# Token-major outputs on 32-column tiles in the HGRN heads of a float32 two-block layer

## The edit

The output of a head is computed with tokens on the partitions. Each 32-token chunk writes its own 32 partitions of the bank, with AT or QDEC as the 32-column stationary operand and VG or the state as the 128-column moving one. The square sum becomes a reduction along the free axis on VectorE, the logarithm and exponential act on 128x4 values, and the scaled output is turned back by four transposes. The copy of the output on ScalarE and the product with ones on TensorE are gone. The states are issued ahead of the forget line (which moves behind the fourth state) and of `KG`; the gate's silu moves beside that of q, and a table load is placed ahead of the square. Some semaphores are merged.

```diff
                 if o is not None:
                     for t in range(TT):
-                        pe.matmul(PB[6][:, t * P:(t + 1) * P], VG[:, t, :], AT[:, t, :], start=True, stop=False)
+                        for b in range(P // HC):
+                            pe.matmul(PB[6][b * HC:(b + 1) * HC, t * P:(t + 1) * P], AT[:, t, b * HC:(b + 1) * HC],
+                                      VG[:, t, :], start=True, stop=(t + b == 0))
                         for b in range(P // HC):
                             c_ = t * (P // HC) + b
                             if c_:
                                 pe.wait_ge(g_st, o * (NC - 1) + c_)
-                                mm = pe.matmul(PB[6][:, c_ * HC:(c_ + 1) * HC], ST[:, c_, :],
-                                               QDEC[:, c_ * HC:(c_ + 1) * HC], start=False,
-                                               stop=(b == P // HC - 1))
+                                mm = pe.matmul(PB[6][b * HC:(b + 1) * HC, t * P:(t + 1) * P],
+                                               QDEC[:, c_ * HC:(c_ + 1) * HC], ST[:, c_, :], start=False, stop=True)
                     mm.then_inc(g_out, 1)
...
-                def square_sum():
-                    pe.wait_ge(g_sq, o + 1)
-                    pe.matmul(PB[7][:, :], ONES[:, :], OSQ[:, :], start=True, stop=True).then_inc(g_ss, 1)
...
+                if n is not None and o is not None:
+                    job(G0 + 3, n * 4, free["g"], n * 4 + 4)
+                if o is not None:
+                    pe.wait_ge(g_tok, o + 1)
+                    for t in range(TT):
+                        mm = pe.transpose(PB[6][:, t * P:(t + 1) * P], OTK[:, t, :], IDENT[:, :])
+                    mm.then_inc(g_tr, 1)
+                if n is not None and o is not None:
+                    turn_values(n)
...
@@ scalar
                     if o is not None:
                         high(G0 + 3, n * 4)
+                if o is not None:
+                    act.wait_ge(free["g"], o * 4 + 6)
+                    act.activation(GG[:, :], TG[3][:, :], ACT.Silu).then_inc(g_gate, 1)
+                if n is not None:
                     act.wait_ge(free["g"], n * 4 + 4)
                     act.activation(QG[:, :], TG[1][:, :], ACT.Silu).then_inc(g_sig, 1)
...
+                act.preload_act_table_set("natural_log_exp_and_others")
                 if o is not None:
                     act.wait_ge(g_out, o + 1)
-                    if not second:
-                        act.wait_ge(act_lo, 8 * USE["hgrn_o"] + o)
-                    act.activation(OG[:, :], PB[6][:, :], ACT.Copy)
-                    act.activation(OSQ[:, :], PB[6][:, :], ACT.Square)
-                    act.drain()
-                    act.sem_inc(g_sq, 1)
+                    act.activation(OSQ[:, :], PB[6][:, :], ACT.Square).then_inc(g_sq, 1)
...
-                    act.wait_ge(g_ss, o + 1)
-                    act.activation(OSD[:, :], PB[7][:, :], ACT.Ln, scale=1.0 / P, bias=CST[:, 3:4])
+                    act.wait_ge(g_ms, o + 1)
+                    act.activation(RSQ, MSQ, ACT.Ln, scale=1.0 / P, bias=CST[:, 3:4])
                     act.drain()
-                    act.activation(OSD[:, :], OSD[:, :], ACT.Exp, scale=-0.5).then_inc(g_sd, 1)
-                    act.wait_ge(free["g"], o * 4 + 6)
-                    act.activation(GG[:, :], TG[3][:, :], ACT.Silu).then_inc(g_gate, 1)
+                    act.activation(RSQ, RSQ, ACT.Exp, scale=-0.5).then_inc(g_sd, 1)
...
@@ vector
+                    if not second:
+                        low_of_output(o - 1)
...
+                def forget():
+
                     dve.wait_ge(g_sig, n * 2 + 1)
                     dve.tensor_scalar(FG[:, :], FG[:, :], LBH[:, 1:2], LBH[:, 0:1], MUL, ADD)
                     after(g_f)
-                    dve.tensor_scalar(KG[:, :], FG[:, :], -1.0, 1.0, MUL, ADD)
+
+                if n is not None and o is None:
+                    forget()
                 if o is not None:
-                    if not second:
-                        low_of_output(o - 1)
                     dve.wait_ge(g_inc, o + 1)
                     for k in range(T // HC - 1):
+                        if k == 4 and n is not None:
+                            forget()
...
                 if n is not None:
+                    dve.tensor_scalar(KG[:, :], FG[:, :], -1.0, 1.0, MUL, ADD)
                     dve.wait_ge(g_ln, n + 1)
...
                     after(g_diff)
+                if o is not None:
+                    dve.wait_ge(g_sq, o + 1)
+                    dve.tensor_reduce(MSQ, OSQ[:, :].rearrange("p (t d) -> p t d", t=TT), AX, ADD).then_inc(g_ms, 1)
+                if n is not None:
                     dve.wait_ge(g_exp, n + 1)
...
                 if o is not None:
                     dve.wait_ge(g_sd, o + 1)
-                    stt(OG[:, :], OG[:, :], col("o_norm"), OSD[:, :], MUL, MUL)
-                    dve.drain()
+                    tt(OTK[:, :, :], PB[6][:, :].rearrange("p (t d) -> p t d", t=TT), bc(RSQ, P), MUL)\
+                        .then_inc(g_tok, 1)
                     dve.wait_ge(g_gate, o + 1)
-                    tt(OG[:, :], OG[:, :], GG[:, :], MUL)
+                    dve.wait_ge(g_tr, o + 1)
+                    stt(OG[:, :], PB[6][:, :], col("o_norm"), GG[:, :], MUL, MUL)
                     after(g_fin)
```

More of the change, by code:

```diff
@@ L194, in block_kernel @@
         OSQ = at("hg_out_sq", 190, [P, T])
-        OSD = at("hg_out_dev", 192, [P, T])
+        OTK = at("hg_out_tok", 192, [P, TT, P])
+        MSQ, RSQ = SMALL[:, 48:48 + TT], SMALL[:, 52:52 + TT]
         VF = at("hg_v_feature", 194, [P, T])
@@ L313, in block_kernel @@
         v_turned = sem("v_turned")
-        v_gelu, v_ms, v_sd, v_ready = sem("v_gelu"), sem("v_ms"), sem("v_sd"), sem("v_ready")
+        v_gelu, v_ms, v_ready = sem("v_gelu"), sem("v_ms"), sem("v_ready")
         wsp_t, wsp_r, sp_done, u_ready, oa_ready = (sem("wsp_t"), sem("wsp_r"), sem("sp_done"), sem("u_ready"),
@@ L322, in block_kernel @@
         decay_ready, kn_read = sem("decay_ready"), sem("kn_read")
-        kk_sq, kk_ss, rk_ready, rk_done, bulk_ready = (sem("kk_sq"), sem("kk_ss"),
-                                                              sem("rk_ready"), sem("rk_done"), sem("bulk_ready"))
+        sums_ready, kk_ss, rk_done, bulk_ready = (sem("sums_ready"), sem("kk_ss"),
+                                                              sem("rk_done"), sem("bulk_ready"))
         gn_act = sem("gn_act")
@@ L348, in block_kernel @@
         g_vt, g_vc = sem("g_vt"), sem("g_vc")
-        g_sig, g_gate, g_f, g_ln, g_diff, g_exp, g_ops, g_sc, g_at, g_kt, g_inc, g_st, g_out, g_sq, g_ss, g_sd, g_fin = (
+        g_sig, g_gate, g_f, g_ln, g_diff, g_exp, g_ops, g_sc, g_at, g_kt, g_inc, g_st, g_out, g_sq, g_ms, g_sd, g_fin = (
             sem("g_" + n) for n in ("sig", "gate", "f", "ln", "diff", "exp", "ops", "sc", "at", "kt", "inc", "st", "out",
-                                    "sq", "ss", "sd", "fin"))
+                                    "sq", "ms", "sd", "fin"))
+        g_tok, g_tr = sem("g_tok"), sem("g_tr")
         half_done = sem("half_done")
@@ L734, in job @@
             def job(c0, r, fr, n, kt=8, m=P, hi=AH, lo=AL, k0=0, ready=None, bank=None,
-                    spare=None, amid=None):
+                    spare=None):
                 s = c0 % 2
@@ L747, in job @@
                                        start=(k == 0 and n_ == 0), stop=(k == kt - 1 and n_ == 2))
-                    if k == 2 and amid:
-                        amid()
                 mm.then_inc(job_done, 1)
@@ L873, in key_norm @@
                 pe.wait_ge(lr_sig, 3)
-                pe.wait_ge(kk_sq, 1)
+                pe.wait_ge(sums_ready, 1)
                 for j in range(JA):
@@ L887, in bonus_sum @@
             def bonus_sum():
-                pe.wait_ge(rk_ready, 1)
+                pe.wait_ge(sums_ready, 2)
                 pe.wait_ge(lr_sig, 2 * JA)
@@ L1352, in hgrn @@
                     job(G0 + 5, 0, free["g"], 6)
-                    turn_values(0, None)
+                    turn_values(0)
                     job(G0 + 6, 0, free["g"], 6)
@@ L1400, in hgrn, with turn_values @@
                 else:
-                    part(W0 + 1, (free["go"], 2), "hgrn_o", 0, 2, HH, HL)
-                def square_sum():
-                    pe.wait_ge(g_sq, o + 1)
-                    pe.matmul(PB[7][:, :], ONES[:, :], OSQ[:, :], start=True, stop=True).then_inc(g_ss, 1)
[L1406 to L1413, removed]
-                        if not second:
[L1415 to L1419, removed]
+                    part(W0 + 1, (free["go"], 2), "hgrn_o", 0, 4, HH, HL)
+                if n is not None and o is not None:
[7 more added lines that the diff above has]
+                    turn_values(n)
+            def turn_values(n):
                 pe.wait_ge(free["g"], n * 4 + 5)
@@ L1527, in _ @@
```

(18 more changed lines are left out.)

## What the kernel has to compute

```python
proj = h @ w_in
q_x, f_x, i_x, g_x = jnp.split(proj, [HK, 2 * HK, 2 * HK + HV], axis=-1)
f = lb + (1.0 - lb) * jax.nn.sigmoid(f_x)
q = heads(jax.nn.silu(q_x)); k = heads(1.0 - f); log_f = heads(jnp.log(f)); v = heads(i_x)
b = jnp.cumsum(log_f, axis=3)                    # within a chunk
q_rel = q * jnp.exp(b - b_ref); k_rel = k * jnp.exp(b_ref - b)
a = jnp.where(causal, einsum('bhncd,bhnsd->bhncs', q_rel, k_rel), 0.0)
o_intra = einsum('bhncs,bhnse->bhnce', a, v)
q_dec = q * jnp.exp(b); k_dec = k * jnp.exp(b_last - b)
# over the 16 chunks:  o_inter = q_dec @ state;  state = exp(b_last) * state + k_dec^T v
o = rms_norm(o_intra + o_inter, o_norm) * jax.nn.silu(g_x)
return o @ w_o
```

## Where the time went without the edit

| what | us |
|---|---|
| timed runs, median of 3 | 1760.75 (1758.5 to 1773.18) |
| span of the profiled execution | 1764.1 |
| PE busy | 1648.9 (93%) |
| DVE busy | 843.9 (48%) |
| ACT busy | 750.5 (43%) |
| POOL busy | 647.9 (37%) |
| one turn of the HGRN loop (L1379 starts at 1228.38 and at 1258.86) | 30.5 |

### Its profile

One profiled execution on the slowest core, in us unless ns is written; L12 is line 12 of the kernel. 1 busy time (PEld: TensorE's weight loads), 2 busy tenths in 40 slices (PEclk: granted clock), 3 DMA queues, 4 the chain that ended last, 5 costly groups with the idle time before them and its releaser, 6 DMA issues.

```text
span 1764.1 us, 28709 instructions
## 1 busy us (share of the span) xinstructions
PE 1648.9 (93%) x10394; PEld 1339.2 (76%) x10394; DVE 843.9 (48%) x1461; ACT 750.5 (43%) x1160; POOL 647.9 (37%) x374
## 2 busy tenths in 40 slices
PE   5999989988889999999999999899999999999996
PEld 4787668856666668878888887788878878888885
DVE  6555768856765645522121245565663532111125
ACT  2333334343744445524142347676764622223231
POOL 4454310004421125634444454233334544444440
PEclk9999999989899999999999999899999999999997
DMA  8622210003111123232333332122222223333331
GB/s 287 203 84 72 72 37 4 4 18 86 53 48 34 30 70 84 84 95 84 104 88 106 91 101 60 48 61 70 71 77 82 57 85 95 96 94 99 92 104 52
DMA packets 250959, 140.35 MB, mean 80 GB/s; under 512 B 10121, under 2 KB 242656, under 8 KB 250864
## 3 DMA queue, kind: packets, MB, share of 16 engines
q1 hardware_dynamic: 249552, 137.12, 26.7%
q0 software_dynamic: 1008, 1.66, 0.3%
q10 hardware_dynamic: 304, 0.26, 0.0%
HBM read 136.93 MB, written 2.10 MB: 79 GB/s over the span
## 4 chain that ended last, share of the span: by engine, by line
issue 40%; PE 24%; POOL 11%; DVE 11%; ACT 5%; DVEq 4%; DMA 2%; ACTq 1%; POOLq 1%; SPq 1%
PE bank L746 13%; POOL w_low L555 10%; DVE hg_state L2062 2%; DVE bank L2059 2%; PE bank L797 2%; PE bank L1035 1%; DVEq L2489 1%; DMA x_tok<-in_x 1%; DVE hg_k_dec L2059 1%; PE bank L1197 1%; PE bank L1196 1%; PE bank L1224 1%; DVEq L2802 1%; SPq L439 1%; ACTq L2008 1%
## 5 line engine op out<-in xcount | busy, mean ns | idle before, releaser
L555 POOL TENSOR_TENSOR w_low<-w_raw,w_high 128x1024 fp32r<-128x1024 f32 (+2 forms) x218 | 516.6, 2370 | 971.5 <-ACT w_high L1486 971.4
L746 PE MATMUL bank<-act_high,w_high 128*128 128x512 f32 x976 | 391.5, 401 | 12.3 <-POOL w_low L555 8.3
L746 PE MATMUL bank<-act_low,w_high 128*128 128x512 f32 x976 | 382.4, 392 | 0.0
L746 PE MATMUL bank<-act_high,w_low 128*128 128x512 f32 x976 | 382.2, 392 | 0.0
L1486 ACT ACTIVATE w_high<-w_raw 128x1024 fp32r<-128x1024 f32 (+2 forms) x218 | 219.1, 1006 | 282.2 <-PE bank L746 269.7
L746 PEld LDWEIGHTS bank<-act_high,w_high 128*128 128x128 f32 x976 | 184.0, 189 | 65.3 <-issue 12.2
L746 PEld LDWEIGHTS bank<-act_high,w_low 128*128 128x128 f32 x976 | 184.0, 189 | 40.1
L746 PEld LDWEIGHTS bank<-act_low,w_high 128*128 128x128 f32 x976 | 183.9, 188 | 38.8 <-issue 2.4
L746 PE MATMUL bank<-hid_high,w_high 128*128 128x512 f32 x472 | 185.1, 392 | 3.8 <-DVE mix_out L2731 3.8
L746 PE MATMUL bank<-hid_low,w_high 128*128 128x512 f32 x472 | 184.4, 391 | 0.0
L746 PE MATMUL bank<-hid_high,w_low 128*128 128x512 f32 x472 | 184.2, 390 | 0.0
(11 more groups left out here) (568 smaller groups left out, 2855.4 us busy)
## 6 DMA issues: line engine op xcount, KB each, us to landing
w_raw<-in_mlp_w SPq DMA_DIRECT2D x128, 512.0 KB, 4.0
w_raw<-in_hgrn_w_in SPq DMA_DIRECT2D x32, 512.0 KB, 4.1
w_raw<-in_w_in SPq DMA_DIRECT2D x29, 512.0 KB, 4.0
w_ada_piece<-in_w_ada SPq DMA_DIRECT2D x5, 2048.0 KB, 16.4
w_raw<-in_w_out SPq DMA_DIRECT2D x8, 512.0 KB, 3.9
w_raw<-in_mla_w_o SPq DMA_DIRECT2D x8, 512.0 KB, 3.9
w_raw<-in_hgrn_w_o SPq DMA_DIRECT2D x8, 512.0 KB, 3.9
w_raw<-in_mla_w_in SPq DMA_DIRECT2D x6, 512.0 KB, 4.0
```

The lines of the kernel that those rows point to most:

```text
L555: gp.tensor_tensor(WL[:, c0 % 2, 0:kt, 0:m], WR[:, c0 % 2, 0:kt, 0:m], WH[:, c0 % 2, 0:kt, 0:m].bitcast(F32), ALU.subtract).then_inc(w_lo, 1)
L746: mm = pe.matmul(bank[0:m, :], w[:, k, 0:m], a[:, k0 + k, :], start=(k == 0 and n_ == 0), stop=(k == kt - 1 and n_ == 2))
```

## A guess before measuring

Two bounds nearly meet: almost always busy TensorE and a VectorE and ScalarE chain. Gains of 0.2 to 0.4 us per head, times six, plus about 1 us in each of the first and last steps, make 3 to 4 us: 1757 us, range 1748 to 1768.

## On the chip

About level: a run takes 0.23% more time than it did.

The changed kernel takes 1772.86 us (median of 20 runs, 1766.32 to 1777.8), the kernel before 1767.54 us (median of 20, 1758.5 to 1773.25). The ratio is 1.0023, 95% interval 1.0013 to 1.0034: slower by about 4 us, with an interval from 2.3 to 6.0 us. The two medians lie 5.3 us apart, inside that interval.

A forecast was written before the change was run, and what follows sets the result against it.

The forecast's parts named there:

- TensorE's saving: TensorE's output phase and square sum: 2 us and at most 1.02 us go, four transposes add 0.5; net about 2.3 us per head.
- The rival: TensorE's output phase: full-depth column tiles don't overlap, 62 pieces take 7.1 us, time ends near 1777 us; no separate chance given.
- The cost of scaling and transposes ahead of the turn of v: Before TensorE turns v, it must wait for the new token scaling (0.7 us) and four transposes (0.5 us).
- the chain's gain: VectorE and ScalarE chain: state copies start sooner, g_diff comes about 0.7 us sooner, exponentials and products 1.4 us sooner.
- ScalarE's part: ScalarE drops the output copy and takes its table load ahead of the square; exponentials put 1.4 us sooner, g_diff 0.7.
- Outside the loop: First and last steps over the heads: about 1 us of gain in each.

## Looking back

### Why the prediction was wrong

The forecast was 1757 us against 1760.75, a small gain; measured was 1772.86 against 1767.54, slower by 0.23%. The median of before that it started from rested on three runs and moved up by 6.8 us with 20. The time lies 4.9 us above the range of 1748 to 1768, so that shift alone accounts for leaving it. The direction was wrong too, and that is the fault of the mechanism.

**The main cause of the slowdown.** Each turn of the loop over heads got 0.80 us longer (30.48 to 31.28). In the program's order the token-major output is scaled on VectorE and turned back by four transposes before TensorE turns the next head's values v, and that path sets the length of a loop turn. From the products that the next scores need to the end of the turn it takes 14.07 us, against 13.08 before: 0.99 us more. With the scaling and the transposes alone taken out, that stretch was 13.10 us, the turn 30.28 us and the kernel 0.9971 of before (0.9952 to 0.9991). Against this 0.99 us stood a gain of only 0.19 us ahead of the products. With VectorE's old order of the states put back those products start 0.56 us sooner than before (16.84 us after the state products begin, against 17.40), so the 0.19 is what was left of 0.56 after the new order had cost 0.37 (17.21). By the code the cost of 0.99 us is one of order: the transposition of v reads another tile and writes another bank than that of the output, and VectorE scales v (from 1264.11 us) ahead of the output (from 1264.72). What turning v first would give no run shows.

**Where TensorE's saving went: right in kind.** I said that TensorE would lose about 2.3 us of work per head and spend most of it waiting; no single number of the trace gives the 2.3. The 32-column tiles overlap even better than put (0.026 us per piece, not 0.039), the output phase then waits for the states and lasts 3.78 us in place of 4.36, and the weight loads wait 2.15 us ahead of the transposes, where 0.55 us was the wait before. The rival, that such tiles would not overlap and the time would end near 1777 us, falls: the kernel is slower for another reason.

**The cost of scaling and transposes ahead of the turn of v: right in kind and nearly in size.** It was put at 1.2 us and measured 0.99.

**The failed step: the chain's gain.** The chain on VectorE and ScalarE (states, scan, exponentials, products) was to gain more than that cost: the forecast had the differences that feed the exponentials ready 0.7 us sooner and the exponentials and products 1.4 us sooner, so that 0.2 to 0.4 us per head remained. In the trace the scan ends 0.37 us later (11.80 us after the state products begin, before 11.43), the exponentials start 0.17 us sooner (14.86, before 15.03) and the products 0.19 us. Two things were missed, and both are GpSimd's subtractions that make the low half of each weight tile, which I had counted for the product `k_dec` alone.

- VectorE's forget line (the gate from the sigmoid), moved behind the fourth state, starts inside a subtraction and takes 2.15 us in place of 0.55. It now stands in the chain of states.
- That is not the limit, though. With the forget line moved behind the first state it took 0.55 us again and the scan could start 1.64 us sooner, but it started inside the next subtraction, took 2.52 us, and ended 11.46 us after the state products begin, as late as before the change. In the kernels before and after that subtraction ends 10.35 and 10.36 us in: the high half that it subtracts is made once the projection behind the state products (job 1) has run, so it doesn't move when the states do. With the old order of the states the scan ended at 11.43. With the early forget line and that subtraction cut to one of eight slices it ended at 10.18, and the loop turn fell from 30.92 to 29.65 us. So the scan was held by GpSimd already in the kernel before, where its 1.59 us in place of 1.23 told of it; while that subtraction stood there, issuing the states sooner brought nothing, and it cost 0.38 us per turn (31.28 against 30.90 with the old order).

The Trainium skill, page "SBUF — State Buffer", section "Who interferes with whom", says that a VectorE instruction with two SBUF inputs contends with a GpSimd instruction that reads SBUF, that one in a two-port mode contends with GpSimd too, and that whichever issues first keeps the shared ports for its whole length. The traces agree: the scan ended 1.08 us after the subtraction both before (1.59 us long) and with the early forget line (2.52 us long), while the state updates, which read PSUM, took at most 0.351 us in every run.

ScalarE's part was near: from the end of the scan to the first exponential 3.06 us in place of 3.60, a gain of 0.54 us where about 0.7 was put.

**Outside the loop** I put about 1 us of gain in each of the first and last steps. The last gained 0.41 us. The first, the step of head 1, lost 1.49 us: its products started 0.40 us sooner (15.40 us after the state products, before 15.80), but from there to the next turn it took 16.28 us, before 14.39. TensorE waited 5.06 us ahead of the transposes there (2.66 before the turn of v in the kernel before), and the granted clock over the stretch behind the wait was 0.75 of full speed (0.83 before), so part of it ran at the lower of the two levels, 1.2 GHz. Two runs tell the shares of the 1.89 us. With the old order of the states put back, the scaling and the transposes still in place, the same stretch took 15.35 us, 0.96 more than before, at a clock of 0.84 behind a wait of 3.49 us. Without the scaling and the transposes it took 15.52 us, 1.13 more than before, at 0.73 behind a wait of 4.55 us. So about 1 us is the scaling and the transposes, and about 0.9 us went with the lower clock.

### What to carry to other kernels

Price a change of order with the other engine's schedule beside it: here the scan and the forget line took their usual time only where no GpSimd subtraction was already running, and a stretched duration in the old trace (a scan of 1.59 us where others take 1.23) points to what really sets its end. Work taken off a saturated TensorE was worth nothing here, where another chain arrived at the same point half a microsecond later (the 0.55 us wait of before); there, look at what the new layout adds to that chain (here 0.99 us of scaling and turning back) before counting what it saves. And ask whether what it adds must stand ahead of the next head's work, or only does so in the program. In a loop, split the turn at one event that all variants share; here the split showed at once that one part took two values only.

### What the hardware showed unexpectedly

Four 32-column tiles with all 128 rows overlap in float32: 40 pieces started within 1.02 us, 0.026 us each, against 0.115 us for full-width pieces of the old output phase and 0.039 us (1.17 us for 30) for the 32-row tiles. And which of VectorE and GpSimd was stretched went with which was running first. In the kernel before, a subtraction started at 1230.87 us, while `KG` ran on VectorE (0.43 us from 1230.55); the low half of the output followed in 0.68 us, and it was the subtraction that took 2.95 us in place of 2.40. In the change, the same low half started 0.61 us into a subtraction and took 2.34 us.
